# Norm rows as columns, a bias as a product, and down rows multiplied one by one in an expert-retrieval trunk

## The edit

Four things change. The first norm of the convolution module is multiplied by 1/rms only; its scale and shift are applied after the transposition, where they are per-partition columns (`K.mcols`), which are made once at the end of the attention phase. The bias of the last product is added by a product with a row of ones. The gate row (`mrow`) and the two rows of the second norm (`pair`) are loaded for the context tile and once for all latent tiles. The down products of a gather follow each other, both halves of a row and then the next row. To make room, the down ring has five slots, the norm rows of the first job lie in the up ring, and the ring of diagonals for the taps has 8 tiles for 12.

```diff
 # end of the attention phase, TensorE; ScalarE then copies the four results to K.mcols
+                pe.wait_ge(row_done, 4 * 3)
+                pe.wait_ge(scaled, 4)
+                pe.wait_ge(masked, N)
+                pe.wait_ge(p_copied, N)
+                for r, out in enumerate((ps_s[:, 0], ps_s[:, 1], ps_t[:, 0], ps_t[:, 1])):
+                    for j in range(4):
+                        last = nc.tensor.matmul(out[:, 2 * j:2 * j + 2], mod[mod_lanes(r), 2, j * P:(j + 1) * P],
+                                                ident[mod_lanes(r), mod_lanes(r)], start=True, stop=True)
+                    last.then_inc(cols_done, 1)
...
-    R = 6
+    RU, RV = 6, 5
-    LEAD, NPE, BATCH = 2, 5, 12
+    LEAD, NPE, BATCH = 2, 5, 8
-        nrows = early[:, 6144:10240].rearrange("p (s a d) -> p s a d", s=2, a=2)
+        nrows = uring[:, 0:4].rearrange("p (s a) d -> p s a d", s=2)
...
 # SyncE
-                    load_pair(("norm", i), mod_row(i, 1), mod_row(i, 0))
-                            load_pair(("mix", i), mod_row(i, 2), io["cv_b_pw2"][0])
+                        if k == 2 and i < 2:
+                            if i:
+                                sp.wait_ge(S["mixed"], 1)
+                            sp.dma_start(mrow[:], mod_row(i, 2).partition_broadcast(P)).then_inc(S["mrow_in"], 16)
-                    load_pair(("keys", i), mod_row(i, 4), mod_row(i, 3))
+                    if i < 2:
+                        if i:
+                            sp.wait_ge(S["h2_done"], 1)
+                        for a, kind in enumerate((4, 3)):
+                            sp.dma_start(pair[:, a, :], mod_row(i, kind).partition_broadcast(P)).then_inc(S["pair_in"], 16)
...
 # VectorE, first norm and mix
-                    m = own(V.scalar_tensor_tensor(y, x[:, i, :], rstd[...], pair[:, 0, :], ALU.mult, ALU.mult))
-                    V.tensor_tensor(y, y, pair[:, 1, :], ALU.add).then_inc(S["h1_done"], 1)
+                    V.tensor_scalar(y, x[:, i, :], rstd[...], None, ALU.mult).then_inc(S["h1_done"], 1)
-                    m = own(V.tensor_tensor(y, ps[:, 3, :], pair[:, 1, :], ALU.add))
-                    m = own(V.tensor_tensor(y, y, pair[:, 0, :], ALU.mult))
+                    m = own(V.tensor_tensor(y, ps[:, 3, :], mrow[:], ALU.mult))
...
 # ScalarE, after the transposition
-                    nc.scalar.copy(hT1[:].rearrange("p k t -> p (k t)"), ps[:, 2, :]).then_inc(S["hTa_done"], 1)
+                    for k in range(KD):
+                        shift, scale = (K.mcols[:, a, k, stream(i):stream(i) + 1] for a in range(2))
+                        nc.scalar.activation(hT1[:, k, :], ps[:, 2, k * P:(k + 1) * P], ACT.Identity, bias=shift, scale=scale).then_inc(S["hTa_done"], 1)
-                            yield 58 + 4 * (m // BATCH)
+                            yield 58 + m // 3
...
 # TensorE, taps, last product, down products
-                            yield 60 + 4 * (m // BATCH)
+                            yield 58 + m // 3
+                    pe.wait_ge(S["brow_set"], 2)
+                    for a in range(2):
+                        last = nc.tensor.matmul(ps[:, 3, a * 512:(a + 1) * 512], ones[32 * a:32 * a + 1, :], brow[32 * a:32 * a + 1, :], start=False, stop=True)
-                        for a in range(2):
-                            for g in range(4):
-                                r = 4 * c + g
-                                n = JOBS * PICKS + r // 2 if in_uring(j, r) else down_count(j, r)
-                                ring, landed, used = (uring, u_in, S["u_used"]) if in_uring(j, r) else (vring, v_in, S["v_used"])
-                                if a == 0:
-                                    pe.wait_ge(landed[n % R], 16 * (n // R + 1))
-                                first = (16 * g + c % 16) * 32 + (16 if c < 16 else 0)
+                        for g in range(4):
+                            r = 4 * c + g
+                            n = JOBS * PICKS + r // 2 if in_uring(j, r) else down_count(j, r)
+                            ring, size, landed, used = (uring, RU, u_in, S["u_used"]) if in_uring(j, r) else (vring, RV, v_in, S["v_used"])
+                            pe.wait_ge(landed[n % size], 16 * (n // size + 1))
+                            first = (16 * g + c % 16) * 32 + (16 if c < 16 else 0)
+                            for a in range(2):
                                 last = nc.tensor.matmul(ps[32 * g:32 * g + 32, j % 2, a * 512:(a + 1) * 512], wz[:, first:first + 32],
-                                                        ring[:, n % R, a * 512:(a + 1) * 512], start=(c == 0), stop=(c == P // 4 - 1))
-                                if a == 1:
-                                    last.then_inc(used, 1)
+                                                        ring[:, n % size, a * 512:(a + 1) * 512], start=(c == 0), stop=(c == P // 4 - 1))
+                            last.then_inc(used, 1)
```

More of the change, by code:

```diff
@@ L425, in phase_attention @@
         const_in, kv_turned, kv_copied, kv_out = (K.sem("at_" + n) for n in ("const_in", "kv_turned", "kv_copied", "kv_out"))
+        cols_done = K.sem("at_cols_done")
         rot_done, rot_step, roped = (K.sem("at_" + n) for n in ("rot_done", "rot_step", "roped"))
@@ L628, in _ @@
                 copy_o(NT - 1)
+                act.wait_ge(cols_done, 4)
+                for r, src in enumerate((ps_s[:, 0], ps_s[:, 1], ps_t[:, 0], ps_t[:, 1])):
+                    nc.scalar.copy(K.mcols[:, r // 2, 4 * (r % 2):4 * (r % 2) + 4, :], src[:, 0:8].rearrange("p (j s) -> p j s", s=2))
 def mm640(nc, ps, b, lhsT, rhs):
@@ L1345, in phase_trunk @@
         sb = lambda n, s, d=F32: mem.enter_context(nc.sbuf_tensor("t_" + n, s, d))
-        uring, vring = sb("uring", [P, R, D]), sb("vring", [P, R, D])
+        uring, vring = sb("uring", [P, RU, D]), sb("vring", [P, RV, D])
         hT0 = vring[:].rearrange("p r d -> p (r d)")[:, 0:KD * T].rearrange("p (k t) -> p k t", k=KD)
@@ L1352, in phase_trunk @@
         hring, sring = sb("hring", [P, 3, D]), sb("sring", [P, 3, PH, 2, P])
-        early = sb("early", [P, 10240])
+        early = sb("early", [P, 9696])
         s01 = early[:, 0:4096].rearrange("p (t h a n) -> p t h a n", t=2, h=PH, a=2)
         h01 = early[:, 4096:6144].rearrange("p (t d) -> p t d", t=2)
-        nrows = early[:, 6144:10240].rearrange("p (s a d) -> p s a d", s=2, a=2)
+        nrows = uring[:, 0:4].rearrange("p (s a) d -> p s a d", s=2)
         glu = early[:, 0:KD * CPAD].rearrange("p (k c) -> p k c", k=KD)
@@ L1365, in phase_trunk @@
         wg, wq = sb("wg", [P, 2, KD, P]), sb("wq", [P, 2, KD, P])
-        grow, pair = sb("grow", [P, D]), sb("pair", [P, 2, D])
+        grow, pair, mrow = sb("grow", [P, D]), sb("pair", [P, 2, D]), sb("mrow", [P, D])
+        brow = sb("brow", [P, 512])
         sg, sd, ones = sb("sg", [P, 2, P]), sb("sd", [P, P]), sb("ones", [P, P])
@@ L1382, in phase_trunk @@
             "eid_turned", "eidT_set", "u_used", "gelu_ready", "wgt_ready", "wgt_turned", "cleared", "wz_set", "wz_late", "v_used", "gated", "summed",
-            "pair_in", "pair_used", "h1_done", "turned1", "hTa_done", "wg_used", "g_done", "sig_done", "glu_done", "padded",
+            "pair_in", "mrow_in", "brow_in", "brow_set", "h1_done", "turned1", "hTa_done", "wg_used", "g_done", "sig_done", "glu_done", "padded",
             "diag_ready", "tap_done", "block_out", "tapped", "ones_set", "mean_done", "centred", "squared", "var_done", "sd_root", "scaled1", "silu_done",
@@ L1387, in phase_trunk @@
         wq_in, wg_in = [K.sem(f"t_wq_in{a}") for a in range(2)], [K.sem(f"t_wg_in{a}") for a in range(2)]
-        u_in = [K.sem(f"t_u_in{r}") for r in range(R)]
-        v_in = [K.sem(f"t_v_in{r}") for r in range(R)]
+        u_in = [K.sem(f"t_u_in{r}") for r in range(RU)]
+        v_in = [K.sem(f"t_v_in{r}") for r in range(RV)]
         u_tab = io["peer_u"].rearrange("l e d -> (l e) d")
@@ L1401, in scores_of @@
             return sring[:, j - 2 if j < NT else (j - NT) % 3]
[L1403 to L1411, removed]
         at_slot = lambda of, s: [i for i in range(NT) if of(i) == s]
@@ L1427, in load_q @@
                     sp.dma_start(wq[:, n % 2].rearrange("p k c -> p (k c)"), io["peer_w_q"][layer, b]).then_inc(wq_in[n % 2], 16)
[L1429 to L1434, removed]
                 mod_row = lambda i, kind, layer=1: K.modrows[stream(i), (layer * 6 + kind) * D:(layer * 6 + kind + 1) * D]
                 def for_glu(i):
-                    yield 2
-                    load_pair(("norm", i), mod_row(i, 1), mod_row(i, 0))
                     for b in range(KD):
@@ L1455, in for_post @@
                         sp.dma_start(wq[:, n % 2].rearrange("p k c -> p (k c)"), io["cv_w_pw2"][0, k * P:(k + 1) * P, :]).then_inc(wq_in[n % 2], 16)
-                        if k == 2:
-                            load_pair(("mix", i), mod_row(i, 2), io["cv_b_pw2"][0])
+                        if k == 2 and i < 2:
```

(60 more changed lines are left out.)

## What the kernel has to compute

```python
def modulate(h, shift, scale):
    return h * (1 + scale) + shift

def mixer_odd(h, w_pw1, b_pw1, w_dw, b_dw, ln_g, ln_b, w_pw2, b_pw2):
    u = h @ w_pw1 + b_pw1
    u = u[..., :D_CONV] * jax.nn.sigmoid(u[..., D_CONV:])
    u = depthwise_conv(u, w_dw) + b_dw
    u = jax.nn.silu(layernorm(u, ln_g, ln_b, LN_EPS))
    return u @ w_pw2 + b_pw2

def peer(h, w_q, keys, u_tab, v_tab):      # per block xb of 128 tokens
    ...                                    # product keys: 8 heads, top 16 of 16 x 16
    eidx = jnp.take_along_axis(cidx, pos, axis=-1)
    g = jax.nn.softmax(sv, axis=-1)
    act = jax.nn.gelu(jnp.einsum('thkd,td->thk', u_tab[eidx], xb), approximate=False)
    wgt = (g * act.astype(jnp.float32)).astype(xb.dtype)
    return jnp.einsum('thk,thkd->td', wgt, v_tab[eidx])

# layer 1
hp = modulate(rmsnorm(xp, norm_g[layer, 0]), sp1, cp1)   # hs the same, with the latents' rows
xp = xp + gp1 * mixer_odd(hp, ...)
hp = modulate(rmsnorm(xp, norm_g[layer, 1]), sp2, cp2)
xp = xp + gp2 * peer(hp, ...)
```

## Where the time went without the edit

| | |
|---|---|
| time, median of 3 runs | 4961.85 us (4946.66 to 4968.25) |
| the profiled execution: its own time | 4959.9 us |
| its span | 4958.1 us |
| busy: TensorE, VectorE, GpSimd, ScalarE | 68%, 56%, 56%, 14% |
| bytes moved by DMA | 1566.71 MB |
| gathers of up rows, of down rows | 1280, 1216 + 64 |
| GpSimd idle before a down gather, ended by TensorE, from 1100 to 4900 us | 405.0 us, 247 times |
| TensorE idle before a down product, ended by its DMA, same stretch | 1076.1 us |
| mean granted TensorE clock | 0.814 |

### Its profile

One profiled execution on the slowest core, in us unless ns is written; L12 is line 12 of the kernel. 1 busy time (PEld: TensorE's weight loads), 2 busy tenths in 40 slices (PEclk: granted clock), 3 DMA queues, 4 the chain that ended last, 5 costly groups with the idle time before them and its releaser, 6 DMA issues. The chain is left out here.

```text
span 4958.1 us, 56857 instructions
## 1 busy us (share of the span) xinstructions
PE 3391.9 (68%) x21830; PEld 1461.3 (29%) x21830; DVE 2781.7 (56%) x6868; ACT 696.5 (14%) x1860; POOL 2787.9 (56%) x2579
## 2 busy tenths in 40 slices
PE   8895786793666666666667577667666766666677
PEld 4442674441000321322132144234312411210011
DVE  1358444587665576545666656555656655556520
ACT  1045221110000031000012013102201200000000
POOL 0000000167777677666767756665767676677775
PEclk9995998896776787877788788888878877776789
DMA  5160001499999999999999999999999999999999
GB/s 206 54 272 11 17 5 45 165 348 333 372 374 377 387 363 379 375 389 367 379 379 369 371 388 359 377 374 372 363 379 369 349 374 378 354 376 373 376 387 358
DMA packets 425904, 1566.71 MB, mean 316 GB/s; under 512 B 50118, under 2 KB 51233, under 8 KB 419105
## 3 DMA queue, kind: packets, MB, share of 16 engines
q0 software_dynamic: 369088, 1342.53, 71.3%
q1 hardware_dynamic: 56248, 220.46, 11.7%
q10 hardware_dynamic: 298, 0.09, 0.0%
HBM read 1559.79 MB, written 3.10 MB: 315 GB/s over the span
## 5 line engine op out<-in xcount | busy, mean ns | idle before, releaser
L2141 PE MATMUL t_ps<-t_vring,t_wz 128*32 128x512 f32 x4864 | 1761.6, 834 | 1092.5 <-DMA t_vring<-in_peer_v,t_eidT 1077.7
L1637 DVE SCALAR_TENSOR_TENSOR t_uring<-t_uring,t_hring 128x1024 f32<-128x1024 f32 x1024 | 1253.5, 1224 | 1165.3 <-DMA t_uring<-in_peer_u,t_eidx 1162.6
L1516 POOL DMA_INDIRECT t_vring<-in_peer_v,t_eidT x1216 | 1382.8, 1137 | 701.9 <-PE t_ps L2141 407.4
L1502 POOL DMA_INDIRECT t_uring<-in_peer_u,t_eidx x1280 | 1335.1, 1043 | 508.9 <-issue 374.7
L2141 PEld LDWEIGHTS t_ps<-t_vring,t_wz 128*32 128x32 f32 x4864 | 263.3, 127 | 2324.1 <-DMA t_vring<-in_peer_v,t_eidT 1941.5
L1492 POOL MEMSET t_wz<- 128x2064 f32 x1 | 1.8, 1817 | 907.2 <-POOLq L126 907.2
L1637 DVE SCALAR_TENSOR_TENSOR t_uring<-t_uring,t_early 128x1024 f32<-128x1024 f32 x256 | 312.5, 1221 | 165.0 <-DMA t_uring<-in_peer_u,t_eidx 164.3
L1858 ACT ACTIVATE t_early<-ident,vec 128x128 f32<-128x128 f32 x775 | 234.8, 388 | 200.2 <-PE t_ps L2045 197.0
L2027 PE MATMUL t_ps<-t_hT,t_wg 128*128 128x128 f32 x1280 | 186.8, 313 | 65.8 <-DMA t_wg<-in_cv_w_pw 65.8
L2027 PEld LDWEIGHTS t_ps<-t_hT,t_wg 128*128 128x128 f32 x1280 | 178.7, 227 | 117.4 <-issue 111.6
L2045 PE MATMUL t_ps<-t_early 128*128 128x128 f32 x1550 | 193.8, 282 | 6.3 <-PE t_ps L2096 0.9
(11 more groups left out here) (359 smaller groups left out, 3705.1 us busy)
## 6 DMA issues: line engine op xcount, KB each, us to landing
t_wq<-in_peer_w_q SPq DMA_DIRECT2D x112, 512.0 KB, 7.0
ev_mod_ring<-in_mod_w SPq DMA_DIRECT2D x48, 1024.0 KB, 10.0
t_wg<-in_cv_w_pw SPq DMA_DIRECT2D x80, 512.0 KB, 7.4
t_uring<-in_peer_u,t_eidx POOLq DMA_INDIRECT x1280, 6.3
t_wq<-in_cv_w_pw SPq DMA_DIRECT2D x40, 512.0 KB, 10.6
t_vring<-in_peer_v,t_eidT POOLq DMA_INDIRECT x1216, 6.4
t_pair<-modrows SPq DMA_DIRECT2D x25, 512.0 KB, 10.3
ev_wring<-in_ab_w_in SPq DMA_DIRECT2D x21, 512.0 KB, 3.5
```

The costliest lines, as they stand in the source:

```text
L1502: pool.indirect_dma_start(uring[:, slot(n), :], None, u_tab, bass.IndirectOffsetOnAxis(ap=eidx[:, s % 2, r:r + 1], axis=0)).then_inc(u_in[ ...
L1516: pool.indirect_dma_start(vring[:, slot(n), :], None, v_tab, index).then_inc(v_in[slot(n)], 16)
L1637: V.scalar_tensor_tensor(uring[:, n % R, :], uring[:, n % R, :], 1.0, h_of(j), ALU.mult, ALU.mult, accum_out=dots[:, j % 2, r:r + 1]).then ...
L2141: last = nc.tensor.matmul(ps[32 * g:32 * g + 32, j % 2, a * 512:(a + 1) * 512], wz[:, first:first + 32], ring[:, n % R, a * 512:(a + 1) * ...
```

## Timing with the edit

The kernel now needs 2.3% less time.

The whole change takes 4841.42 us (median of 9 runs, 4814.25 to 4853.51) where the kernel before takes 4947.35 us (median of 10 runs). The ratio is 0.9766, with a 95% interval of 0.9742 to 0.9789: 106 us gained.

The account below looks back on a forecast made before the run. The prediction took the DMA engines, 96 to 99% busy, to bound the trunk from about 950 us to the end. Sum: 4962 - 33 (loads) - 8 (gaps) + 3 (attention's end) = 4924 us, 8 in 10 between 4885 and 4960.

Parts of the forecast that it names:

- As the engines already show 98%, I give this only 8 us: Trunk: a down row frees its slot after its own products, so GpSimd waits less for TensorE; 8 us saved.
- The loads: Trunk, pair tile: 30 loads of 512 KB become 6; the 12.6 MB less save 33 us of unhidden DMA time.
- Five slots for six: Down ring: GpSimd's waits for TensorE should shrink even with five slots for six; no cost of its own in the sum.
- Products at the end of attention: End of attention: 16 small products and four copies stand on the path and add 3 us, an estimate.
- The strongest way to the other side: Convolution stages: a row's four records on the same 32 TensorE columns add 130 us, about 5050 us; unlikely (slower: 0.10).
- The reason that I gave against this way: TensorE, down products: rows that pile up can overlap with the next row's products; no size given.

## Afterwards

### Why the prediction had the direction right and the size wrong

The main cause of the 106 us gained is the moment at which a down row frees its slot. With the order of the down products alone changed, both halves of a row and then the next row, the kernel took 4760.6 us for 4946.4; with the same order, but the slots of four rows freed together after the last product, it took 5075.6 us. I forecast a gain of 38 us and 106 were measured. GpSimd issues up and down gathers in one order, so a wait for a slot of either ring holds back both. A down slot is freed by TensorE, an up slot by VectorE's dot product:

| kernel | time, us | GpSimd's wait for a down slot, us | for an up slot, us | both |
|---|---|---|---|---|
| row order alone | 4761 | 219 | 123 | 341 |
| row order, eight diagonals | 4797 | 223 | 144 | 366 |
| row order, five slots | 4797 | 304 | 95 | 399 |
| the whole change, first norm's scale and shift left out | 4833 | 291 | 115 | 406 |
| the whole change | 4841 | 293 | 113 | 406 |
| row order, five slots and eight diagonals | 4857 | 299 | 123 | 422 |
| the whole change, with 30 loads again | 4882 | 299 | 149 | 447 |
| before | 4946 | 407 | 97 | 504 |
| row order, slots freed by groups of four | 5076 | 527 | 80 | 607 |
| the whole change, products in groups of four again | 5643 | 1186 | 91 | 1277 |

With the two waits added, no kernel of the ten is out of the order of the times; the wait for a down slot alone does not (eight diagonals and five slots take the same time with 223 and 304 us). The sizes agree roughly. Against the kernel before: 163 us less wait and 186 us less time with the row order alone, 99 and 106 less in the whole change, 103 and 129 more with the late release, 773 and 696 more with groups and five slots. The waits are of one trace each, the times medians. The higher clock that comes with the row order (0.933 for 0.817) did not help where the slots were freed late (0.913, 5076 us); whether it adds to the 186 us is open.

- **"As the engines already show 98%, I give this only 8 us": this is the step that failed.** It priced the shorter waits of GpSimd for a slot, once each down row frees its own. The runs gave 186 us for the turned order alone, with six slots and all loads as before. I read a DMA share of 0.98 as a queue that can take no more. In the profile of the kernel before itself, the share was 0.99 at 360 GB/s and 1.03 at 414 GB/s:

```profile
2400.00:2420.00 20.00, 12.96 (x32) 1.89 (x30) 15.71 (x44) 2.06 (x4) 15.63 (x15) 0.68 0.99 360
...
2460.00:2480.00 20.00, 13.67 (x79) 8.07 (x80) 10.70 (x26) 0.37 (x1) 13.39 (x12) 0.91 1.03 414
```

  The trunk as a whole, at 370 GB/s, lay 11% below that stretch of the same run. With the row order alone and the same bytes, the trunk ran at 390 GB/s and a share of 0.99:

```profile
950.00:4762.10 3812.10, 2865.03 (x10436) 1098.72 (x10434) 2350.41 (x6007) 443.80 (x1278) 2722.28 (x2560) 0.94 0.99 390
```

  The bytes per second of the best stretch were the measure to take, not the share. The Trainium skill says so ("Perfetto Trace Analysis", Identifying the Most-Contended Engine): sixteen engines make the occupancy misleading, and HBM utilization is to be used. The traces agree: 0.98 and 0.99 went with 370 and 390 GB/s. GpSimd's waits for TensorE, 405 us from 1100 to 4900 us, stood in the table before and were most of the gap.

- **The loads: 33 us of DMA time for 24 loads less.** The size was near: with 30 loads for 6 the whole change took 4881.6 us for 4841.4, 40 us more. The mechanism is not shown: both trunks moved 379 GB/s, which fits DMA time, but GpSimd's wait for up slots also grew by 36 us, and VectorE stood 38 us longer before the second norm, where it needs the loaded rows.

- **Five slots for six: taken as harmless, which was wrong.** I said the waits should shrink "even with five slots". They do against the kernel before, but with the row order the lost slot costs some 37 us (4797.3 for 4760.6). Eight diagonals for twelve, which I did not price at all, cost some 36 us (4796.8), and both together 97 (4857.4). So the change gives back about half of what the row order brings, to make room for its other parts, which are worth only 16 us net (4857.4 to 4841.4).

- **Products at the end of attention: 3 us.** In the trace of the whole change they run from 399.6 to 404 us, and the time from the start of ScalarE's last copy of attention to the next phase's first product grows from 6.9 us in the kernel before to 11.2 us: 4 us.

- **The strongest way to the other side, four records of a row one after the other on the same 32 columns that fill TensorE:** a row took 1.90 us at the full clock, near the 2.1 us that I had, and came every 2.56 us where no slot was waited for. But the trunk's mean granted clock was 0.94, not 0.82, and TensorE was busy 75% of the trunk (2897 of 3885 us). I took the price at a clock that the change itself did away with. The reason that I gave against this way holds: behind a block of other products, the twelve records of three waiting rows took 2.58 us, where the four of one row take 1.90:

```profile
2437.97 2.58 PE L2139 MATMUL t_ps<-t_vring,t_wz 128*32 128x512 f32 x12
```

One amount stays open. The five slots and eight diagonals with the row order took 4857 us, the whole change with all its loads back 4882 us; of these 24 us some 4 are the products after attention, and the rest no run explains. It may be the loads' second copies, which SyncE issued only after the first had landed: before the multiplication that needs the rows VectorE stood 54.4 us there and 22.6 us with five slots and eight diagonals. Single traces differ by as much where nothing was edited: from GpSimd's first gather to the first diagonal 746 us with the row order alone and 770 us with eight diagonals beside it.

### What to carry to other kernels

When one queue feeds several rings in a fixed order, look at how long a slot is held after its data has landed before you count slots: freeing each row by its own products was worth 186 us, and one slot of six some 37 us. Add up the waits of the issuing engine for all its rings, not for the one that was changed. A loop order that looks neutral (all first halves, then all second halves) can tie the release of four buffers to the last arrival. Take the room for an improvement from a buffer that nobody waits for, and measure each ring that shrinks by itself and together.

### What the runs showed of the hardware that I had not expected

- The busy share of the DMA engines hardly tells throughput: 0.99 went with 360 GB/s and 1.03 with 414 GB/s in the kernel before, and over the trunk 0.98 with 370 before, 0.98 with 379 after and 0.99 with 390 in the kernel before with the row order alone.
- Where no slot is waited for, GpSimd's gathers follow each other in 0.94 to 1.02 us each and 0.30 us between them: 2.56 us for a pair of 512 KB each, 410 GB/s at a DMA share of 1.03. Whether GpSimd or the DMA engines set this pace is not shown. Nor is it always reached: with the row order and eight diagonals, from 1400 to 1500 us, GpSimd hardly waited for a slot either, but some gathers took 1.46 to 1.95 us, and 379 GB/s flowed.
- TensorE's granted clock followed the order of the same products: with that order alone turned, its mean rose from 0.817 to 0.933. In the kernel before, from 2400 to 2420 us, TensorE was busy 12.96 us, in groups, at a granted clock of 0.68, so part of the time at 1.2 GHz. In the kernel after, from 2320 to 2340 us, it was busy 13.30 us at the full 2.4 GHz, with a row every 2.56 us and 0.66 us idle between:

```profile
2320.00:2340.00 20.00, 13.30 (x28) 2.47 (x28) 9.88 (x17) 0.31 (x1) 15.29 (x16) 1.00 1.03 410
```

  Yet a high clock alone did not give the time: with rows multiplied one by one but slots freed by groups it stood at 0.913, and the kernel took 5075.6 us.
